# A mixture-of-experts loop: one pass per table entry in place of a separate path for further blocks of tokens

**Profile.** The page is one execution under the profiler, slowest core; times in us unless marked ns, Lnnn a source line. Parts: engine busy times, 40 slices in busy tenths (PEclk is TensorE's granted clock), DMA queues, the critical chain, the costliest instruction groups (busy, mean ns, idle before and its releaser), DMA issues.

```text
span 1119.7 us, 13859 instructions
## 1 busy us (share of the span) xinstructions
PE 1054.8 (94%) x5316; PEld 434.9 (39%) x5317; DVE 397.2 (35%) x697; ACT 232.7 (21%) x467; POOL 15.4 (1%) x26
## 2 busy tenths in 40 slices
PE   8989998999999998999999999999999999999996
PEld 7765453333333333333333333333333333333332
DVE  7682347333333333333333222233223322223326
ACT  3333210222222222222222211122112221112212
POOL 1003000000000000000000000000000000000000
PEclk9999898999999999999999999999999999999998
DMA  9750242999999999999999999999999999999992
GB/s 325 271 226 1 105 158 117 428 431 430 427 426 430 430 426 437 433 432 431 432 431 432 431 431 433 432 432 431 431 431 432 432 434 433 433 426 428 427 429 86
DMA packets 28556, 421.82 MB, mean 377 GB/s; under 512 B 5325, under 2 KB 5965, under 8 KB 11546
## 3 DMA queue, kind: packets, MB, share of 16 engines
q1 hardware_dynamic: 28346, 420.93, 88.8%
q10 hardware_dynamic: 192, 0.66, 0.2%
HBM read 420.11 MB, written 1.46 MB: 377 GB/s over the span
## 4 chain that ended last, share of the span: by engine, by line
PE 50%; DMA 39%; DVE 8%; issue 1%; ACT 1%; SPq 0%; DVEq 0%; ACTq 0%
DMA ring<-in_w_dram 39%; PE ps L866 27%; PE ps L888 8%; PE ps L597 4%; PE ps L714 3%; PE ps L925 1%; DVE area L1631 1%; DVE area L1609 1%; DVE area L1605 1%; DVE area L1612 1%; PE ps L576 1%; PE ps L847 1%; PE ps L858 1%; DVE area L1606 1%; PE ps L661 1%
## 5 line engine op out<-in xcount | busy, mean ns | idle before, releaser
L866 PE MATMUL ps<-ring,area 128*64 128x512 f32 x2048 | 452.9, 597 | 21.7 <-DMA ring<-in_w_dram 21.7
L866 PEld LDWEIGHTS ps<-ring,area 128*64 128x64 f32 x2048 | 145.5, 138 | 312.2 <-issue 265.1
L888 PE MATMUL ps<-ring,area 128*64 128x512 f32 x992 | 224.9, 595 | 0.0
L1605 DVE TENSOR_SCALAR area<-ps 128x512 f32<-128x512 f32 x31 | 21.4, 692 | 369.8 <-PE ps L866 369.8
L1631 DVE TENSOR_TENSOR area<-area,ps 128x1024 f32<-128x1024 f32 (+1 forms) x96 | 116.5, 1214 | 55.6 <-PE ps L925 55.6
L888 PEld LDWEIGHTS ps<-ring,area 128*64 128x64 f32 x992 | 67.5, 136 | 120.6 <-issue 118.3
L1256 ACT ACTIVATE area<-area 128x512 f32<-128x512 f32 x31 | 19.5, 630 | 426.9 <-DVE area L1605 426.9
L1597 DVE SCALAR_TENSOR_TENSOR y_sb<-ps,gcol,y_sb 64x512 fp32r<-64x512 f32 x62 | 46.5, 750 | 98.5 <-ACT y_sb L1201 98.1
L925 PE MATMUL ps<-y_sb,giveT 128*128 128x512 f32 x192 | 69.4, 444 | 12.0 <-DVE area L1631 12.0
L838 PE MATMUL ps<-area 128*64 128x512 bf16 x558 | 66.1, 382 | 0.0
L1201 ACT ACTIVATE y_sb<-ps,gcol 64x512 fp32r<-64x512 f32 x62 | 42.4, 684 | 92.4 <-PE ps L888 91.6
(11 more groups left out here) (232 smaller groups left out, 636.8 us busy)
## 6 DMA issues: line engine op xcount, KB each, us to landing
ring<-in_w_dram SPq DMA_DIRECT2D x60, 4096.0 KB, 20.0
ring<-in_w_dram SPq DMA_DIRECT2D x72, 2048.0 KB, 17.1
area<-in_w_o_dram SPq DMA_DIRECT2D x1, 4096.0 KB, 12.9
area<-in_w_in_dram SPq DMA_DIRECT2D x1, 2560.0 KB, 16.3
area<-in_w_in_dram SPq DMA_DIRECT2D x1, 2336.0 KB, 9.2
area<-in_w_in_dram SPq DMA_DIRECT2D x1, 2048.0 KB, 20.6
lnb<-in_ln_g_dram SPq DMA_DIRECT2D x3, 512.0 KB, 10.4
lnb<-in_ln_b_dram SPq DMA_DIRECT2D x3, 512.0 KB, 11.6
```

The source lines that it names most:

```text
L866: last = mm(ps_gu[g * BLK:(g + 1) * BLK, c, :], x[:, spot(k), :], half_of(w, c, g), start=False, stop=(k == KT - 1))
L888: last = mm(ps_y[g * BLK:(g + 1) * BLK, :], hT[:, c, h, :], w2_t[:, h, c, g * 512:(g + 1) * 512], start=False, stop=(h == 1 and c == 3))
L1605: v.tensor_scalar(g_sb, ps_gu[:, 0, :], LIMIT, None, ALU.min).then_inc(gate, 1)
```

**Timings so far.**

| | before |
|---|---|
| time, median of 3 runs | 1122.31 us (1121.15 to 1122.79) |
| time of the profiled execution | 1121.48 us |
| its span | 1119.7 us |
| PE, DVE, ACT busy | 94%, 35%, 21% |
| HBM read | 420.11 MB, 377 GB/s over the span |
| the chain that ended last | PE 50%, DMA 39%, DVE 8%, issue 1% |
| load of the count on PE (32 times) | median 306 ns, first at 175.6 us |
| first fetch for expert 1 | issued at 186.98 us |

**Computes.**

```python
def _moe(h, w_router, b_router, w1, b1, w2, b2):
    B, T, D = h.shape
    xt = h.reshape(B * T, D)                                  # the kernel treats all 288 tokens at once
    logits = (xt @ w_router + b_router).astype(jnp.float32)
    top_val, top_idx = lax.top_k(logits, TOP_K)               # TOP_K = 4, N_EXPERTS = 32
    top_w = jax.nn.softmax(top_val, axis=-1)
    gates = jnp.einsum('nk,nke->ne', top_w, jax.nn.one_hot(top_idx, N_EXPERTS, dtype=jnp.float32)).astype(h.dtype)
    out = jnp.zeros_like(xt)
    for e in range(N_EXPERTS):
        gu = xt @ w1[e] + b1[e]                               # w1[e]: 1024 x 2048
        gate = jnp.minimum(gu[:, :D_FF], SWIGLU_LIMIT)
        up = jnp.clip(gu[:, D_FF:], -SWIGLU_LIMIT, SWIGLU_LIMIT)
        act = (up + 1) * (gate * jax.nn.sigmoid(SWIGLU_ALPHA * gate))
        out = out + gates[:, e:e + 1] * (act @ w2[e] + b2[e]) # w2[e]: 1024 x 1024
    return out.reshape(B, T, D)
```

**Modification.** DVE makes a table of passes from the counts of tokens: every expert has one pass, and one more for each further 64 tokens. The table (`passes`) holds the expert and the offset of the first slot of up to 50 passes, and the number of passes less 3. It is turned into a row by two small products on PE and copied by ACT. PE, ACT, DVE, SP and GpSimd loop over the passes up to a bound from the table, and PE, DVE and SP load the number of the expert in each turn (DVE the offset as well). Each pass fetches its weights. `more_tokens` is gone on all engines, and the waits of the last pass take a register's value where they took a constant.

```diff
@@ -61,10 +61,11 @@
     U_OFF = KI_OFF + HEAD_DIM + N_HEADS
     KW = HEAD_DIM + N_HEADS
     LAST_BLK = -(-TOK // BLK)
+    MAXP = NE + TOK * TOP_K // BLK
     SLOT = 2 * 2 * F
     NSLOT = 6
     FIRST_WIDE = 9
-    PAST_WIDE = 29
+    NARROW_END = 3
...
@@ -123,14 +123,16 @@
         flat = score[:, :, :].rearrange("p t n -> p (t n)")
         shifted, kept, expo, weighed = (flat[:, i * NT * NE:(i + 1) * NT * NE].rearrange("p (t e) -> p t e", t=NT)
                                         for i in range(4))
+        n_pass, incl, past = (flat[:, (4 * NT + i) * NE:(4 * NT + i + 1) * NE] for i in range(3))
         chosen = sb("chosen", [P, NT, NE])
         chosen_b = sb("chosen_b", [P, NT, NE], BF16)
         gate_b = sb("gate_b", [P, 3, NT, NE + 1], BF16)
         kv_flat = kv_rows[:, :, :].rearrange("p t n -> p (t n)")
         gate_w, place = (kv_flat[:, i * NT * (NE + 1):(i + 1) * NT * (NE + 1)].rearrange("p (t e) -> p t e", t=NT)
                          for i in range(2))
-        blocks_f = sb("blocks_f", [1, 3, NE])
-        blocks_i = sb("blocks_i", [1, 2, NE], I32)
+        pass_no = sb("pass_no", [P, 1])
+        pass_cols = sb("pass_cols", [P, 2])
+        passes = sb("passes", [1, 2 * MAXP + 1], I32)
...
             return slice(e, e + 1) if isinstance(e, int) else bass.ds(e, 1)
+
+        def expert_of(engine, p):
+
+            return engine.value_load(passes[0:1, col(p)], min_val=0, max_val=NE - 1)
+
+        def offset_of(engine, p):
+
+            return engine.value_load(passes[0:1, col(p + MAXP)], min_val=0, max_val=(LAST_BLK - 1) * BLK)
+
+        def narrow_from(engine):
+
+            engine.wait_ge(passes_ready, 2)
+            return engine.value_load(passes[0:1, 2 * MAXP:2 * MAXP + 1], min_val=NE - NARROW_END,
+                                     max_val=MAXP - NARROW_END)
+
+        def last_pass(engine):
+
+            return narrow_from(engine) + (NARROW_END - 1)
 
```

The fetch, on SP (GpSimd's loop of semaphore increments takes its bound from the table too):

```diff
-            def load(e, s):
+            def load(p, e, s):
 
                 src = w1_part(col(e), s) if s < 4 else w2_v[col(e), s - 4]
-                sp.wait_ge(slot_free[s], e)
+                sp.wait_ge(slot_free[s], p)
                 sp.dma_start(ring[:, s, :], src.rearrange("e p n -> p (e n)")).then_inc(w_in_slot[s], 16)
 
-            def load_pair(e, s):
+            def load_pair(p, e, s):
 
                 src = w1_v[col(e), s // 2] if s < 4 else w2_whole[col(e)]
-                sp.wait_ge(slot_free[s], e)
-                sp.wait_ge(slot_free[s + 1], e)
+                sp.wait_ge(slot_free[s], p)
+                sp.wait_ge(slot_free[s + 1], p)
                 sp.dma_start(ring[:, s:s + 2, :], src.rearrange("e p n -> p (e n)")).then_inc(w_in_slot[s], 16)
 
-            with sp.Fori(1, FIRST_WIDE) as e:
+            narrow = narrow_from(sp)
+            with sp.Fori(1, FIRST_WIDE) as p:
+                e = expert_of(sp, p)
                 for s in range(NSLOT):
-                    load(e, s)
-            with sp.Fori(FIRST_WIDE, PAST_WIDE) as e:
+                    load(p, e, s)
+            with sp.Fori(FIRST_WIDE, narrow) as p:
+                e = expert_of(sp, p)
                 for s in range(0, NSLOT, 2):
-                    load_pair(e, s)
-            for e in range(PAST_WIDE, NE):
+                    load_pair(p, e, s)
+            with sp.Fori(0, NARROW_END) as i:
+                p = narrow + i
+                e = expert_of(sp, p)
                 for s in range(NSLOT):
-                    load(e, s)
+                    load(p, e, s)
```

PE, ahead of the loop, at the end of a turn, and at the last pass:

```diff
+            pe.wait_ge(pass_cols_ready, 1)
+            for i in range(2):
+                last = mm(ps_pass[:, i, :], pass_cols[:, i:i + 1], ident[:, :], start=True, stop=True)
+            last.then_inc(pass_rows, 1)
             keep_warm(4)
             turn_x(x_first_sb, 1, x_gathered)
             keep_warm(4)
             pe.wait_ge(gate_split, 1)
             turn_pick(pick, ps_g, slice(0, 1), giveT_done)
             pe.wait_ge(bias_ready, 1)
-            pe.wait_ge(blocks_ready, 1)
...
-            def more_tokens(e):
-
-                more = pe.value_load(blocks_i[0:1, 0, col(e)], min_val=0, max_val=LAST_BLK - 1)
-                with pe.If(more > 0):
...
-                        for t in range(NT):
-                            x_combine(t, x_comb_done[t])
-                            pe.wait_ge(x_acc_done[t], b + 1)
+            end = last_pass(pe)
...
-                    pe.wait_ge(w_in_slot[4], 16 * NE)
+                    pe.wait_ge(w_in_slot[4], 16 * (e + 1))
                     down_half(0, 0)
                     turn_half(1)
-                    pe.wait_ge(w_in_slot[5], 16 * NE)
+                    pe.wait_ge(w_in_slot[5], 16 * (e + 1))
...
-                    start_sum(0)
+                    start_sum(0, e)
                     pe.wait_ge(y_act, 1)
                     pe.wait_ge(y_dve, 1)
                     add_last(0)
                     for t in (1, 2):
-                        start_sum(t)
+                        start_sum(t, e)
                         add_last(t)
                     return
                 pe.wait_ge(y_ready, e + 1)
@@ -1021,17 +998,16 @@
                 combine(2, comb_done[2])
                 down_products(e, 1, True)
                 pe.wait_ge(giveT_ready, e + 2)
-                turn_pick(pick, ps_g, col(e + 1), giveT_done)
-
-            more_tokens(0)
-            with pe.Fori(0, NE - 1) as e:
+                turn_pick(pick, ps_g, col(expert_of(pe, e + 1)), giveT_done)
+
+            with pe.Fori(0, end) as e:
                 expert(e)
-                more_tokens(e + 1)
-
-            def start_sum(t):
+
+            def start_sum(t, e):
 
                 n = tiles[t][1]
-                pe.wait_ge(acc_done[t], NE)
+                for u in ((0,), (2, 1), ())[t]:
+                    pe.wait_ge(acc_done[u], e + 1)
                 for g in range(2):
                     mm(ps_sum[t][0:n, g, :], ident[0:n, 0:n], out_acc[0:n, t, g * 512:(g + 1) * 512],
                        start=True, stop=False)
```

ACT and DVE:

```diff
+            act.wait_ge(pass_rows, 1)
+            copy(passes[:, 0:2 * MAXP].rearrange("p (i n) -> p i n", i=2), ps_pass[:, :, 0:MAXP]).then_inc(passes_ready, 1)
+            end = last_pass(act)
...
-            more_tokens(0)
-            with act.Fori(0, NE - 1) as e:
+            with act.Fori(0, end) as e:
                 expert(e)
-                more_tokens(e + 1)
-            expert(NE - 1, last=True)
+            expert(end, last=True)
```

```diff
-            count = ps[0:1, 5, NE:2 * NE]
-            n_more, n_incl, n_excl = (blocks_f[:, i, :] for i in range(3))
-            link(v.tensor_scalar(n_more, count, float(BLK), None, ALU.is_gt))
+            count = ps[:, 5, NE:2 * NE]
+            link(v.tensor_scalar(n_pass, count, float(BLK), 1.0, ALU.is_gt, ALU.add))
             for b in range(2, LAST_BLK):
-                link(v.scalar_tensor_tensor(n_more, count, float(b * BLK), n_more, ALU.is_gt, ALU.add))
-            link(v.tensor_tensor_scan(n_incl, n_more, n_more, 0.0, ALU.add, ALU.bypass))
-            link(v.tensor_tensor(n_excl, n_incl, n_more, ALU.subtract))
-            v.tensor_copy(blocks_i[:, 0, :], n_more)
-            v.tensor_copy(blocks_i[:, 1, :], n_excl).then_inc(blocks_ready, 1)
+                link(v.scalar_tensor_tensor(n_pass, count, float(b * BLK), n_pass, ALU.is_gt, ALU.add))
+            link(v.tensor_tensor_scan(incl, n_pass, n_pass, 0.0, ALU.add, ALU.bypass))
+            v.tensor_scalar(passes[:, 2 * MAXP:2 * MAXP + 1], incl[0:1, NE - 1:NE], -float(NARROW_END), None, ALU.add)\
+                .then_inc(passes_ready, 1)
+            link(v.tensor_scalar(past, incl, pass_no[:, :], None, ALU.is_le))
+            v.tensor_reduce(pass_cols[:, 0:1], past, AX, ALU.add)
+            link(v.tensor_tensor(n_pass, n_pass, past, ALU.mult))
+            link(v.tensor_reduce(pass_cols[:, 1:2], n_pass, AX, ALU.add))
+            v.tensor_scalar(pass_cols[:, 1:2], pass_cols[:, 1:2], pass_no[:, :], -float(BLK), ALU.subtract, ALU.mult)\
+                .then_inc(pass_cols_ready, 1)
```

```diff
+            end = last_pass(dve)
 
             def expert(e, last=False):
 
                 if not last:
                     dve.wait_ge(giveT_done, e + 1)
-                    one_hot(pick, place[:, :, col(e + 1)], first_slots).then_inc(pick_ready, 1)
+                    following = expert_of(dve, e + 1)
+                    slots = iota_slot[:, bass.ds(offset_of(dve, e + 1), BLK)]
+                    one_hot(pick, place[:, :, col(following)], slots).then_inc(pick_ready, 1)
...
                 dve.wait_ge(slot_free[4], e + 1)
-                select(col(e + 1))
+                select(col(following))
...
-            more_tokens(0)
-            with dve.Fori(0, NE - 1) as e:
+            with dve.Fori(0, end) as e:
                 expert(e)
-                more_tokens(e + 1)
-            expert(NE - 1, last=True)
+            expert(end, last=True)
```

(66 more changed lines are left out.)

**Outcome.** Run time stayed within half a per cent, down by 0.44%.

| | before | after |
|---|---|---|
| time, median of 5 runs | 1122.31 us (1121.15 to 1123.99) | 1117.34 us (1116.44 to 1119.34) |
| ratio | | 0.9956, 95% interval 0.9941 to 0.9970 |
| span of the profiled execution | 1119.7 us | 1115.9 us |
| last product of the routing ends | 175.91 us | 177.30 us |
| pause of PE ahead of expert 0 | 4.28 us | 0.94 us |

A forecast was written before the change was run, and what follows sets the result against it. The fetch of the experts' weights was taken to bound the kernel from 211 us on; 3.0 us from the pause and most of the clock's 2.1 us, less 1.4 us, gave 3.3 us gained: 1119.0 us, range 1115.8 to 1124.2.

The forecast's parts named there:

- the pause: PE ahead of expert 0: without the jump, 4.28 us of issue falls to some 1.3 us, 3.0 us gained.
- the clock: Expert 0's up products, 15.86 us against 13.76 us next turn: lower clock costs 2.1 us, most of it won back.
- the table: Ahead of the loop: two products, a copy and DVE's longer list cost some 1.4 us.
- the sum of all changes inside the loop: In each turn one register load and skipped branch per engine go, one or two loads come behind existing waits: 0.
- The strongest rival: Ahead of expert 0: entering the loop makes the pause, which stays while the table's 1.4 us are paid: 1123.7 us.

**Why the prediction was right, and where it was incomplete.**

**The main cause.** The kernel is faster because PE no longer jumps over the long body of the removed path, the code for further blocks of tokens, which these data never run. Before, the first such jump took 3.34 us of PE's sequencer (median of 32: 0.21 us) and made a pause of 4.28 us right ahead of expert 0. With that path left out of the kernel before on PE alone, ahead of the loop and in the turns, it took 1116.16 us, 0.9947 of the time (0.9931 to 0.9964), against 0.9956 for the whole change; with a jump about as long put back into the changed kernel, the time rose from 0.9956 to 1.0026 of the kernel before. In the kernel before, a jump over one product in the same place made a pause of 1.17 us, so it is the length of what is jumped over, not the load and the branch.

**Where the loop is bound.** The prediction said that the fetch of the weights bounds the loop, at 428 to 431 GB/s, and passes each shift of its start on to the end. That holds. From the first request for expert 1 to the last landing:

| kernel | first request, us | last landing, us | between, us |
|---|---|---|---|
| before | 186.98 | 1096.69 | 909.7 |
| changed | 182.51 | 1092.88 | 910.4 |
| changed, PE held back 6 us by a wait | 191.32 | 1100.87 | 909.6 |
| changed, long jump put back | 192.15 | 1101.82 | 909.7 |
| before, PE without jumps | 180.14 | 1090.43 | 910.3 |
| before, jump ahead of the loop only | 186.82 | 1096.48 | 909.7 |
| before, jumps in the turns only | 181.58 | 1096.42 | 914.8 |
| before, a short jump ahead of the loop, long ones in the turns | 186.04 | 1101.09 | 915.1 |

Starts differ by 12 us, and the stretch between by 0.8 us, but for the last two lines, where PE's long jump falls into a turn (see below).

**The sum.** The prediction had 3.0 us from the pause, most of 2.1 us from the clock (1.7 us by its sum), and 1.4 us for the table: 3.3 us net. The two profiles give:

- the pause: 4.28 - 0.94 = 3.34 us, where 3.0 us were expected. What is left, 0.94 us, holds PE's load of the loop's bound.
- from PE's start on expert 0 to the end of its up products: 180.19 to 197.10 us before, 178.24 to 192.62 us after, 16.91 - 14.38 = 2.53 us. More than the prediction took, for it counted only part of the 2.1 us of the up products and left out the four products of the bias ahead of them, 1.07 us before and 0.65 us after. A pause of 6.3 us made with a wait alone brought the up products back to 16.17 us, so the pause is enough for that.
- the table: from the start of the last full gather to the last routing product it is 7.84 us before (168.07 to 175.91) and 8.74 us after (168.56 to 177.30): 0.90 us, where 1.4 us were expected.

3.34 + 2.53 - 0.90 = 4.97 us, and the medians differ by 4.97 us. That they agree to the last digit is chance. The spans of the two profiled executions differ by 3.8 us only: the one of after reached the last gather 0.49 us late, which leaves 4.5 us (the first weights are asked for 4.47 us earlier), and the fetch's stretch is 0.7 us longer, within its spread of 0.8 us. In expert 0's turn DVE, held up by three loads of registers, begins on the up products 0.28 us after their end (192.90 against 192.62 us; 0.04 us before); that is a cost inside the loop which the prediction put at nothing, and by these numbers it is at most a part of the 0.7 us. The prediction of 1119.0 us was 1.7 us too high: 0.3 us by the pause, 0.8 us by the clock (2.53 us against 1.7 us booked) and 0.5 us by the table.

**What was incomplete.** The prediction put the sum of all changes inside the loop at 0. For this change that is nearly so, but the reasoning behind it was not whole. The prediction charged the pause to the jump ahead of the loop and took the jumps in the turns for free. They were free only because the first had been paid. With the path ahead of the loop left out and the one in the turns kept, the kernel took 1121.42 us, no gain (0.9983 to 1.0007): the first jump in a turn then took 6.94 us, twice as long as ahead of the loop, in the midst of the weight fetch, PE paused for 5.84 us at the end of the first turn, and the fetch lost 5.1 us for want of free slots (914.8 against 909.7 us). With the path ahead of the loop kept and the one in the turns left out, it took 1122.20 us (0.9989 to 1.0008). Removing either place alone gains nothing; the change gains because it removes both.

**The strongest rival** in the prediction was that entering the loop makes the pause, so that the pause would stay. It fell: with PE's jumps gone, the loop is entered 0.02 us after the last product of the routing.

**Why a first jump is slow.** From 176 to 181 us, before and after, the DMA queues moved (packets, MB, share):

```profile
q8 instruction: 2, 0.03, 2.8%
```
```profile
q8 instruction: 1, 0.02, 1.7%
```

Before there are two packets of instructions of 16 KB in that stretch and after there is one. In the kernel with the jumps in the turns only, one of 16 KB and one of 8 KB pass in the 8 us around its slow branch (203 to 211 us), beside 3.34 MB of weights:

```profile
q1 hardware_dynamic: 223, 3.34, 99.3%
q8 instruction: 1, 0.02, 0.9%
q14 instruction: 1, 0.01, 0.3%
```

In each of the five kernels measured that have a slow first jump exactly one 16 KB packet of queue 8 falls within the standstill; in the pause of 6.3 us made by a wait there is none. Edits of PE's code alone changed the count of queue 8 over the whole execution and left that of queue 14 as it was: 11 packets in the kernel before, 9 without PE's path, 10 with the short jump; 9 in the changed kernel, 10 with the long jump put back. So queue 8 looks like PE's.

This fits a fetch of code at the target of the jump. The Trainium skill says so ("Runtime: NRT & Kernel Launch", section "Instruction fetch mechanics"): a taken branch whose target is not in the window of code at hand forces a DMA fetch before execution goes on. The trace agrees in that the standstill is one of the sequencer, is longer behind the long jump than behind one over a single product (4.28 us of pause against 1.17 us), and doubles where it falls in a turn, beside the weights that fill the queues (3.34 us against 6.94 us). In the changed kernel with a long jump put back it stood behind the branch (0.37 us) and not on it. The later jumps over the same body took 0.21 us each; no run here shows why they did not stall. Nor does the packet fill the standstill: by its share of the 16 engines' time, an estimate, it takes 1.0 us of the 3.4 us ahead of the loop and 1.1 us of the 6.9 us in a turn, so what doubles is not the packet's own time. The fetch as the cause of the standstill is therefore argued, not shown. It is PE's alone: the first branch of ACT over its body took 54 ns and that of DVE 72 ns. Whether that is for their shorter bodies or for another reason stays open.

For the price of a branch, the Trainium skill ("Advanced Engine Details and Errata", section "Control Flow Timing") gives about 108 ns for a compare-and-branch. Here, in the kernel before, the branch over the body takes in the median 208 ns on PE, 56 ns on DVE and 45 ns on ACT, and the measurement decides.

**What to carry to other kernels.**

A path that is never run can cost time: its code lies between the branch and the next instruction. Drop rare bodies where you can (putting them behind the hot code may do as well, but no run here tried it), and look at the longest branch of each sequencer, not at the median. Before a gain is booked for removing one cost that is paid once, ask who pays it next: the cost may move to the next place of its kind, and be dearer there. Where a saturated transfer bounds a loop, what counts ahead of it is the time of its first request; microseconds saved there reached the end here to within 0.8 us, as long as no later standstill of PE kept slots from coming free.

**What the runs showed of the hardware.**

- The same branch of PE took 208 ns in the median, 3.34 to 3.47 us the first time with idle DMA queues, and 6.40 to 6.94 us the first time with queues 98 to 99% busy. The first branch of ACT and of DVE over their bodies took 54 and 72 ns.
- A pause of PE of 4.3 to 6.3 us was followed by a stretch at 1.2 GHz, whether a jump or a wait had made it: by the timeline, up products of 16.0 to 16.4 us against 13.9 us. After a pause of 0.94 us they took 13.9 us, but after one of 1.17 us 15.6 us, in an execution that had run at 1.2 GHz shortly before; so the length of the pause alone does not tell whether the clock falls.
- A load of a register from SBUF took 0.31 us on PE, 0.49 us the first time.
